# Idle products on TensorE around the first tiles, and the shifts of the second half of h made by TensorE

**Profiler page.** One profiled execution on the slowest core, in us unless ns is written; L12 is line 12 of the kernel. 1 busy time (PEld: TensorE's weight loads), 2 busy tenths in 40 slices (PEclk: granted clock), 3 DMA queues, 4 the chain that ended last, 5 costly groups with the idle time before them and its releaser, 6 DMA issues.

```text
span 937.2 us, 16974 instructions
## 1 busy us (share of the span) xinstructions
PE 914.4 (98%) x6752; PEld 858.0 (92%) x6752; DVE 733.2 (78%) x992; ACT 535.0 (57%) x715; POOL 81.7 (9%) x158
## 2 busy tenths in 40 slices
PE   6999999999999999999999999999999999999997
PEld 6899999999978999999979999999998799999996
DVE  4989888788787887886886888887888787666766
ACT  4456776555358555553673585944554764555554
POOL 0122202000000020000001220200000000000000
PEclk9999999999999999999999999999999999999999
DMA  9889877666882677776545985867657366556451
GB/s 355 299 257 303 270 233 245 225 203 204 327 286 102 227 258 251 258 246 200 201 143 169 282 263 203 278 202 251 224 206 278 125 207 198 179 180 207 140 190 46
DMA packets 135132, 209.06 MB, mean 223 GB/s; under 512 B 5536, under 2 KB 104224, under 8 KB 135072
## 3 DMA queue, kind: packets, MB, share of 16 engines
q1 hardware_dynamic: 121248, 162.87, 53.0%
q0 software_dynamic: 13824, 45.36, 13.5%
HBM read 204.28 MB, written 1.05 MB: 219 GB/s over the span
## 4 chain that ended last, share of the span: by engine, by line
PE 76%; DVE 9%; DMA 6%; ACT 5%; issue 3%; SPq 2%; DVEq 0%; ACTq 0%
PE banks L1785 71%; DMA adw<-in_ada_rows 4%; DVE w_lo L1159 4%; DMA raw<-in_w_in 2%; ACT w_hi L631 2%; SPq L455 1%; DVE adw L1152 1%; PE banks L2056 1%; PE banks L1906 1%; PE banks L1925 1%; DVE EF L1687 1%; DVE EF L1622 1%; ACT pbuf L940 0%; ACT AB L858 0%; PE banks L1801 0%
## 5 line engine op out<-in xcount | busy, mean ns | idle before, releaser
L1785 PE MATMUL banks<-h_lo,w_hi 128*128 128x256 f32 x1504 | 423.6, 282 | 2.2 <-DVE h_lo L1220 2.2
L1785 PE MATMUL banks<-h_hi,w_lo 128*128 128x256 f32 x1504 | 420.0, 279 | 0.0
L1785 PE MATMUL banks<-h_hi,w_hi 128*128 128x256 f32 x1504 | 419.7, 279 | 0.0
L1785 PEld LDWEIGHTS banks<-h_lo,w_hi 128*128 128x128 f32 x1504 | 282.7, 188 | 5.6 <-issue 4.0
L1785 PEld LDWEIGHTS banks<-h_hi,w_lo 128*128 128x128 f32 x1504 | 282.8, 188 | 0.9
L1785 PEld LDWEIGHTS banks<-h_hi,w_hi 128*128 128x128 f32 x1504 | 282.7, 188 | 0.0
L1159 DVE TENSOR_TENSOR w_lo<-raw,w_hi 128x2048 fp32r<-128x2048 f32 x96 | 219.3, 2288 | 27.4 <-ACT w_hi L631 26.4
L631 ACT ACTIVATE w_hi<-raw 128x2048 fp32r<-128x2048 f32 x96 | 182.6, 1911 | 98.0 <-PE banks L1785 78.9
L1687 DVE SCALAR_TENSOR_TENSOR EF<-banks,par,EF 128x254 f32<-128x254 f32 (+1 forms) x176 | 76.8, 477 | 57.4 <-ACT EF L1011 52.7
L1711 DVE TENSOR_TENSOR w_lo<-raw,w_hi 128x2048 fp32r<-128x2048 f32 x42 | 96.0, 2285 | 21.5 <-ACT w_hi L1030 21.5
L1152 DVE SCALAR_TENSOR_TENSOR adw<-adw,cbc 128x1024 f32<-128x1024 f32 x66 | 80.2, 1219 | 37.2 <-DMA adw<-in_ada_rows 36.8
(11 more groups left out here) (280 smaller groups left out, 1245.8 us busy)
## 6 DMA issues: line engine op xcount, KB each, us to landing
raw<-in_w_in SPq DMA_DIRECT2D x52, 1024.0 KB, 6.7
raw<-in_ffn_w_up SPq DMA_DIRECT2D x44, 1024.0 KB, 5.1
adw<-in_ada_rows POOLq DMA_DIRECT2D x80, 512.0 KB, 5.6
raw<-in_ffn_w_down SPq DMA_DIRECT2D x22, 1024.0 KB, 4.9
raw<-in_w_out SPq DMA_DIRECT2D x8, 1024.0 KB, 6.8
raw<-in_ret_wo SPq DMA_DIRECT2D x4, 1024.0 KB, 6.5
raw<-in_lru_wo SPq DMA_DIRECT2D x4, 1024.0 KB, 5.1
raw<-in_mla_wo SPq DMA_DIRECT2D x4, 1024.0 KB, 7.1
```

The costliest lines, as they stand in the source:

```text
L1785: ins = MM(ps, lhs, rhs, start=first and n == 0, stop=last and n == 2)
```

**Starting point.**

| | us |
|---|---|
| median of 3 runs | 939.22 |
| the three runs | 939.22, 939.08, 944.42 |
| the profiled execution, its own time | 939.09 |
| its span in the trace | 937.2 |
| TensorE busy in the span | 914.4 (98%) |
| VectorE busy | 733.2 (78%) |
| ScalarE busy | 535.0 (57%) |
| granted TensorE clock, mean | 0.998 |

**Task.**

```python
c_act = jax.nn.silu(c)                                     # (1, 1024)
for l in range(DEPTH):                                     # 2
    mod = c_act @ ada_w[l] + ada_b[l]                      # ada_w[l]: (1024, 6 * 1024)
    sh_m, sc_m, g_m, sh_f, sc_f, g_f = jnp.split(mod, 6, axis=-1)
    h = modulate(rmsnorm(x, mix_pre_g[l]), sh_m, sc_m)     # h * (1 + scale) + shift
    y = mixer_sublayer(h, ...)                             # begins with t = h @ w_in[l]
    x = x + g_m[:, None, :] * rmsnorm(y, mix_post_g[l])
    h = modulate(rmsnorm(x, ffn_pre_g[l]), sh_f, sc_f)
    y = conv_glu(h, ...)
    x = x + g_f[:, None, :] * rmsnorm(y, ffn_post_g[l])
```

**Change tried.** Three things are done. `spin(bank, count)` issues float32 matmuls of 512 columns with the zeroed tile `wbd` as both operands, into PSUM bank 2, and `keep_going` gets a column offset; in all 13 products of `spin` and 10 of `keep_going` stand around the first tiles, the first three ahead of the wait for the constants. Tiles 9 and 11 change from scale tiles on VectorE to shift tiles on TensorE (`ada_first` has 6 tiles now), so all four shift columns of the second half come from TensorE and tiles 12 to 15 are its four scale columns. And on ScalarE and VectorE `split_block(0, 1)` goes behind the second half's modulation and its `h_high` or `h_low`.

```diff
--- before.py
+++ after.py
@@ -104,7 +104,7 @@
     w = np.asarray(ada_w)[0]
     d = w.shape[0]
     tiles = w[:, :d].reshape(d // P, P, d // P, P).transpose(2, 1, 0, 3).reshape(d // P, P, d)
-    return np.ascontiguousarray(tiles[[0, 1, 4, 5]])
+    return np.ascontiguousarray(tiles[[0, 1, 4, 5, 6, 7]])
 
 
 def trunk_kernel(nc, A, consts, out):
@@ -366,7 +366,11 @@
                     half(AB, 1), half(CD, 0), half(CD, 1), grow[:], half(h32, 1), adw[:, 0, :], adw[:, 1, :],
                     half(lat, 0), half(tmp, 0))[t]
 
-        ON_PE = (0, 2, 8, 10)
+        ON_PE = (0, 2, 8, 9, 10, 11)
+
+        def ada0_column(n):
+
+            return DK * (n % 2) + n // 2 if n < DK else DK * (n // 12) + DK // 2 + n % 4
 
         def ada0_landed(n):
 
@@ -450,7 +454,7 @@
 
             sp.dma_start(x[:], A["x"].rearrange("o (c p) d -> p (o c) d", p=P)).then_inc(x_in, 16)
             for n in range(ADA0):
-                row = D * (n % 2) + P * (n // 2)
+                row = P * ada0_column(n)
                 src = A["ada_first"][ON_PE.index(n)] if n in ON_PE else A["ada_rows"][0, row:row + P, :]
                 sp.dma_start(ada0_buf(n), src).then_inc(ada0_landed(n)[0], 16)
                 if n == 3:
@@ -760,12 +764,12 @@
             h_high(0, 0, 0, 0)
             split_block(0, 0)
             h_high(0, 1, 1, 0)
-            split_block(0, 1)
             act.wait_ge(mod_ready.s, 1)
             modulate(0, 0, 0, 1)
             modulate(0, 1, 1, 1)
             h_high(0, 0, 0, 1)
             h_high(0, 1, 1, 1)
+            split_block(0, 1)
             split_block(0, 2)
 
             for l in range(L):
@@ -1138,7 +1142,7 @@
 
             def ada0_sum(n):
 
-                col = DK * (n % 2) + n // 2
+                col = ada0_column(n)
                 dve.wait_ge(*ada0_landed(n))
                 V.scalar_tensor_tensor(ada0_buf(n), ada0_buf(n), 1.0, cbc[:], ALU.mult, ALU.mult,
                                        accum_out=mraw[:, col:col + 1]).then_inc(ada0_red, 1)
@@ -1304,11 +1308,13 @@
             def first_modulation(half):
 
                 ks, bias = slice(4 * half, 4 * half + 4), PC(0, "ada_b", 0, 2 * DK)
-                on_pe, on_dve = slice(4 * half, 4 * half + 2), slice(4 * half + 2, 4 * half + 4)
-                dve.wait_ge(ada0_used, 2 * half + 2)
-                V.tensor_tensor(mod[:, on_pe], PS[:, (7, 5)[half], 2 * P:2 * P + 2], bias[:, on_pe], ALU.add)
-                dve.wait_ge(ada0_red, 6 * half + 6)
-                V.tensor_tensor(mod[:, on_dve], mraw[:, on_dve], bias[:, on_dve], ALU.add)
+                count = (2, 4)[half]
+                on_pe = slice(4 * half, 4 * half + count)
+                dve.wait_ge(ada0_used, 4 * half + 2)
+                V.tensor_tensor(mod[:, on_pe], PS[:, (7, 5)[half], 2 * P:2 * P + count], bias[:, on_pe], ALU.add)
+                dve.wait_ge(ada0_red, 4 * half + 6)
+                if half == 0:
+                    V.tensor_tensor(mod[:, 2:4], mraw[:, 2:4], bias[:, 2:4], ALU.add)
                 V.tensor_tensor(mod[:, 8 + 4 * half:12 + 4 * half], mraw[:, 8 + 4 * half:12 + 4 * half], bias[:, 8 + 4 * half:12 + 4 * half],
                                 ALU.add).then_inc((mod0_evac, mod_evac.s)[half], 1)
                 dve.wait_ge((mod0_evac, mod_evac.s)[half], 1)
@@ -1319,9 +1325,7 @@
             first_modulation(0)
             modulate(0, 0, 0, 0)
             modulate(0, 1, 1, 0)
-            ada0_sum(9)
             h_low(0, 0, 0, 0)
-            ada0_sum(11)
             split_block(0, 0)
             h_low(0, 1, 1, 0)
             for n in range(12, ADA0):
@@ -1786,6 +1790,13 @@
                 return ins
 
 
+            def spin(bank, count):
+
+                for _ in range(count):
+                    MM(PS[:, bank, :], wbd[:, 0, 0, :], wbd[:, 1, :, :].rearrange("p i k -> p (i k)"), start=True, stop=True)
+
+            pe.wait_ge(wbd_zero, 1)
+            spin(2, 3)
             pe.wait_ge(cst_in, 16)
 
             def flat2(t, i):
@@ -1809,10 +1820,10 @@
                     ins = nc.tensor.transpose(PS[:, bank, P * k:P * k + P], g, ident)
                 ins.then_inc(grow_ps.s, 1)
 
-            def keep_going(bank, count):
+            def keep_going(bank, count, col=0):
 
                 for _ in range(count):
-                    MM(PS[:, bank, 0:2 * P], ident, cst[:, 0:2 * P], start=True, stop=True)
+                    MM(PS[:, bank, col:col + 2 * P], ident, cst[:, 0:2 * P], start=True, stop=True)
 
             def weights(l, j):
                 return block_shape(w_hi, l, j), block_shape(w_lo, l, j)
@@ -1838,7 +1849,8 @@
 
             def first_modulation(n):
 
-                half, m = n // DK, n % DK // 2
+                half = n // DK
+                m = n - DK if half else n // 2
                 pe.wait_ge(*ada0_landed(n))
                 col = 2 * P + m
                 for k in range(DK):
@@ -1851,13 +1863,21 @@
                 ins = nc.tensor.transpose(PS[:, k // 4, P * (k % 4):P * (k % 4) + P], ccol[:, 2, k:k + 1].to_broadcast([P, P]), ident)
                 if k % 4 == 3:
                     ins.then_inc(cbc_ps, 1)
+            spin(2, 4)
             first_modulation(0)
+            spin(2, 2)
             to_features(0, 0, 0)
+            spin(2, 2)
             first_modulation(2)
+            spin(2, 2)
             pe.wait_ge(cbc_ev, 2)
             to_features(0, 1, 1)
+            keep_going(1, 8, 2 * P)
             first_modulation(8)
+            first_modulation(9)
+            keep_going(1, 2, 2 * P)
             first_modulation(10)
+            first_modulation(11)
             for l in range(L):
                 def v_product(c, i):
```

**Forecast.** TensorE was taken as the bound, without gaps from `v_product(0,1)` at 39.05. Tile 11 at 35.4 and 7.5 us of steps put that at 42.9: +3.9 on 939.09, plus 0.13 for the median, 943.1; range 939.5 to 947.5.

**Effect.** Slower: a run takes 0.72% more time than it did.

The changed kernel takes 946.56 us (median of 10 runs, 945.67 to 947.16), the kernel before 939.23 (10 runs, 938.74 to 944.42): a ratio of 1.0072 with a 95% interval of 1.0062 to 1.0083, so 7 us slower, clear of noise and under 1%. The forecast was 943.1 with a range of 939.5 to 947.5. The time lies in the range, on the price of the second case (946.5, a late rise or a clock that is lost once), not on that of the likeliest. The profiled execution took 945.67 with a span of 943.9; before, 939.09 and 937.2. The mean granted clock is 0.991 or 0.992 in each of the ten executions, so what the one profile shows of the clock is no exception.

The account below looks back on a forecast made before the run.

Parts of the forecast that it names:

- the second case: Rival at the start on TensorE: clock rises late or is lost once later; 946.5 us, chance 0.24.
- late rise: Rival: spins and transposes don't raise the clock until 14.8, tile 11 at 38.85, product at 46.35, +7.3; shared chance 0.24.
- 39.05 is the number to follow: Start of `v_product(0,1)`, from which TensorE has no more gaps; forecast to move to 42.9.
- The row of steps from tile 11 to block 1's `w_lo`: Behind tile 11: `first_modulation(1)`, modulation, `h_high`, then block 1's hi and lo splits; sum 7.5 us to `v_product(0,1)`.
- The step that failed: TensorE behind the transposes: spins, tiles, `to_features` and `keep_going`, 27.1 us at 2.4 GHz without a wait, to 35.4.
- six `first_modulation` (10.56): TensorE's six shift tiles, two more than before, at 1.76 us for 16 records each: 10.56 us.
- The 24 products with block 0: Value products behind tile 11, 24 x 0.233 = 5.6 us, ending at 41.0 and not binding.
- The rival's line: Clock lost once in one-moving-column `first_modulation` pairs or the gap ahead of `v_product(0,1)`; about late-rise price, shared chance 0.24.
- the case in which the clock never holds: Rival: idle products don't hold the clock, the start runs at 1.2 GHz, product at 69.5, +30, 969; chance 0.08.
- "a good half": Argument against an unheld clock: 13 us of TensorE's row behind the transposes are dense products of 256 and 512 columns.
- "still end near 33.6": VectorE's four last sums of the second modulation, claimed no later than before, hidden behind TensorE's tile 11 at 35.4.
- "all behind it moves with it": Everything behind the start of `v_product(0,1)`, such as query products, loads and next modulation's tiles, claimed to shift equally.

Follow-up runs that it names:

- e10_dense_between: The changed kernel with four `keep_going` ahead of each of tiles 8, 9, 10 and 11 (16 instead of 10): 944.07 us, ratio 1.0053.
- e13_gap_filled: The kernel before with idle products alone, four `keep_going` between tiles 8 and 10, two more between `v_product(1,0)` and `v_product(0,1)`: 942.46 us, ratio 1.0031.
- e1_spread: The changed kernel with the same ten `keep_going` spread out: 4, tile 8, 2, tile 9, 2, tile 10, 2, tile 11: 945.26 us, ratio 1.0058.
- e6_tiles: The kernel before with only tiles 9 and 11 moved to TensorE, no idle products, old order of splits: 944.90 us, ratio 1.0062.
- e9_idle_order: The changed kernel with tiles 9 and 11 back on VectorE, idle products and new order of splits kept: 942.53 us, ratio 1.0044.
- e2_tiles_order: The changed kernel without `spin` and `keep_going` at the start, moved tiles and new order of splits kept: 946.73 us, ratio 1.0069.
- e8_transposes: The changed kernel with the first seven spins replaced by 60 back-to-back transposes of the identity, behind the first eight: 948.39 us in one execution.
- e11_dense_old_order: The changed kernel with four `keep_going` ahead of each of the last four tiles and the old order of splits: 942.28 us, ratio 1.0028.
- e12_idle_held: The kernel before with idle products alone, with four `keep_going` between tiles 8 and 10: 942.50 us, ratio 1.0039.
- e4_order: The kernel before with only block 1's split moved behind the second half's modulation and hi/lo splits: 942.26 us, ratio 1.0030.
- e3_idle: The kernel before with idle products alone, two `keep_going` between tiles 8 and 10, old order of splits: 940.08 us, ratio 1.0013.

**Why the prediction was right in its range, and where it was wrong.**

*Right.* That 39.05 is the number to follow, in the main: `v_product(0,1)` moved by 7.32 us and the median by 7.33. That the two agree so closely is luck: in one and the same profiled execution the span grew by 2.1 us less than `v_product(0,1)` moved in `e10_dense_between` and by 4.9 us more in `e13_gap_filled`. That nothing saves: VectorE's sums lay in gaps (its last ended at 33.5), TensorE's tile 11 became the last input of the second modulation. The row of steps from tile 11 to block 1's `w_lo`, 7.5 us with its latencies: 38.90 to 46.20 is 7.3. The prices at 2.4 GHz: a record of `first_modulation` 0.1065 (0.11 taken), a spin 0.86 (0.87). The first spins do raise the clock: six records in 4.35 us instead of 5.16, so it rose near 5.4 (7.9 was taken), in `e1_spread` near 7.3.

*The step that failed* is the one ahead of the sum, that the clock, once up, stays up: 27.1 us behind the transposes were priced at 2.4 GHz, "with no wait among them". It fell at 29.2, in the pair of tiles 8 and 9. The term "six `first_modulation` (10.56)" measured 1.70 + 1.70 + 4.05 + 3.3 + 3.4 = 14.1, the two `keep_going` between them 1.85 instead of 0.87, and tile 11 ended at 38.9 instead of 35.4. The 24 products with block 0, 5.6 us in the sum, took 7.5, which is why the gap of nearly 2 us that was forecast ahead of `v_product(0,1)` isn't there. The rival's line had the place, "a clock that is lost once later, in the pairs of `first_modulation` with one moving column", but with only a share of 0.24 and priced by a late rise: the late rise itself didn't happen. That its 38.85 for tile 11 meets the 38.9 measured is chance: the rise came near 5.4 and not at 14.8, and the loss took back what this gave. So the time lies near the 946.5 of that case, and in the range, by another course than the one that was priced.

*Signs of it stood in the rows.* 20.5 us of one-column and 128-column records in turn had not raised the clock in the profile of before. The prediction named this for the case in which the clock never holds, and then let "a good half" of dense products settle it for the stretch as a whole. The half isn't spread evenly: eight `keep_going` stand ahead of tile 8, and only two among four tiles. The sign was no proof, as such records did raise the clock in the profile of `e6_tiles`.

*The two smaller ones.* That the four last sums "still end near 33.6" was right for the full change (33.5), where the two sums ahead of them are gone; with these two in place `e9_idle_order` shows the last sum 1.26 us later, behind the second `to_features`. And "all behind it moves with it": the first query product came 7.24 us later than before, the profiled span ended 6.7 us later, since a new wait of 0.92 us stands at 92 us, and the waits behind 200 us came out shorter (the one of 0.72 at 714.68 is gone); in `e2_tiles_order` they came out longer (5.8 us at the query products, 7.8 at the end, with waits of 2.58 at 237 and 1.78 at 723). What sets these later waits was not tried; they are a part of the spread between kernels that should be alike.

*The page's rule.* The Trainium skill (TensorE: Matmul & The Clock Gate, Part 4) has it that the full clock doesn't engage for transposes; the prediction set it beside the late rise. The clock rose during the 60 transposes of `e8_transposes` (8.46 us for all of them, where 12.8 would be the price at 1.2 GHz), so the measurement decides: in float32 and of this size they count. That the time came near the 946.5 of that rule doesn't bear it out, as the clock of the changed kernel rose near 5.4, ahead of its transposes.

**What to carry to other kernels.**

Idle products raised TensorE's clock in some three to six us here (near 5.1 to 8.0, after a start at 1.91), but the clock also has to be held while one-column work follows: eight `keep_going` ahead and two in the middle lost it at 29.2, the same ten spread out lost it at 34.8, and four ahead of each tile held it. They are worth something only if what they speed up ends last; here the first value products had been hidden behind a load and its splits, and no combination of the three parts, nor any other placing tried, was faster than the kernel before. Work moved from an engine with gaps to the engine whose result is waited for costs there what it takes at the clock that this engine then has: 3.4 us a tile at 1.2 GHz, 1.7 at 2.4. How much of this reaches the end is another matter: with the clock held and the old order of splits, `v_product(0,1)` came 3.2 us later with the tiles (`e11_dense_old_order`) than without (`e12_idle_held`), and the ratios, 1.0028 and 1.0039, do not differ beyond their intervals.

**What the runs showed that had not been expected.**

Transposes raise the clock (at 9.5 us on the trace's time, after a start at 3.82). The clock can rise by itself around the first `to_features` and be lost again 0.9 us behind an idle gap of 2.26 us (`e6_tiles`), or fall within one of 2.69 us in the middle of the kernel (`e13_gap_filled`), while a gap of 2.23 us left it alone in the profile of `e4_order`. Executions with the same first three spins differ by when the clock rises: near 5.1 us in the profile of `e13_gap_filled`, 5.4 in that of the changed kernel, 6.7 in `e3_idle`, 7.3 in `e1_spread` and 8.0 in `e12_idle_held`.
